# The feed-forward input product of a two-block transformer kernel by seven half-size block products instead of eight

**Trace summary.** How to read it: one execution, slowest core, us unless ns; L and a number is a source line. 1 busy time by engine, 2 the same in 40 slices (tenths; PEclk the granted TensorE clock), 3 DMA queues, 4 the chain that set the end, 5 groups by cost and what they waited for, 6 DMA issues and landing times.

```text
span 2871.7 us, 47547 instructions
## 1 busy us (share of the span) xinstructions
PE 2648.3 (92%) x20209; PEld 1306.7 (46%) x20209; DVE 799.7 (28%) x1566; ACT 429.1 (15%) x860; POOL 127.6 (4%) x188
## 2 busy tenths in 40 slices
PE   4999789885799999999999999689999998999999
PEld 2443577643244444444433333435556543444444
DVE  5422755424221211121211111424145212112100
ACT  1004114311111111111111110011134201000000
POOL 0000000000000101000100010300000000000000
PEclk8999789887799999999999999799999999999999
DMA  9420000004699999999999999751200111221100
GB/s 350 161 88 1 2 3 1 30 31 205 231 393 402 400 393 398 400 401 401 401 396 397 401 402 402 279 156 59 85 33 30 59 59 59 88 81 66 73 0 29
DMA packets 142356, 563.41 MB, mean 196 GB/s; under 512 B 14640, under 2 KB 47440, under 8 KB 92864
## 3 DMA queue, kind: packets, MB, share of 16 engines
q1 hardware_dynamic: 118608, 515.22, 46.2%
q0 software_dynamic: 12896, 36.48, 3.8%
q10 hardware_dynamic: 10768, 10.49, 1.3%
HBM read 545.37 MB, written 16.78 MB: 196 GB/s over the span
## 4 chain that ended last, share of the span: by engine, by line
PE 79%; DMA 8%; DVE 7%; issue 2%; SPq 2%; ACT 1%; POOL 0%; DVEq 0%; POOLq 0%; ACTq 0%
PE psum L1730 28%; PE psum L2074 18%; PE psum L2097 9%; DMA ring<-in_exp_w 6%; PE psum L2364 5%; PE psum L1825 2%; PE psum L1995 2%; PE psum L2290 2%; SPq L584 2%; DVE arena L1119 2%; PE psum L2267 1%; PE psum L1937 1%; PE psum L1736 1%; PE psum L2083 1%; PE psum L1963 1%
## 5 line engine op out<-in xcount | busy, mean ns | idle before, releaser
L2074 PE MATMUL psum<-ring,arena 128*32 128x512 f32 x6144 | 674.7, 596 | 6.6 <-DMA ring<-in_exp_w 5.6
L1730 PE MATMUL psum<-hT,ring 128*128 128x512 f32 x1456 | 642.4, 602 | 22.3 <-DVE hT L1084 12.7
L1730 PEld LDWEIGHTS psum<-hT,ring 128*128 128x128 f32 x1456 | 279.7, 193 | 369.6 <-issue 369.1
L2074 PEld LDWEIGHTS psum<-ring,arena 128*32 128x32 f32 x6144 | 192.7, 110 | 460.2 <-issue 418.1
L2097 PE MATMUL psum<-ring,arena 128*32 128x256 f32 x6144 | 338.2, 379 | 1.0 <-ACT arena L889 1.0
L2097 PEld LDWEIGHTS psum<-ring,arena 128*32 128x32 f32 x6144 | 196.6, 110 | 130.7 <-issue 1.1
L1451 DVE TENSOR_TENSOR arena<-psum,hT 128x768 f32<-128x768 f32 x32 | 30.7, 958 | 637.4 <-PE psum L2074 637.4
L2364 PE MATMUL psum<-arena,ring 128*128 128x512 f32 x352 | 151.3, 592 | 1.0 <-DVE arena L1068 1.0
L713 ACT ACTIVATE arena<-psum 128x512 f32<-128x512 f32 x74 | 43.5, 598 | 549.8 <-PE psum L1730 517.3
L885 ACT ACTIVATE arena<-arena 128x768 f32<-128x768 f32 x32 | 27.0, 843 | 629.6 <-DVE arena L1453 629.6
L2364 PEld LDWEIGHTS psum<-arena,ring 128*128 128x128 f32 x352 | 66.8, 190 | 85.6 <-issue 85.6
(11 more groups left out here) (363 smaller groups left out, 2313.9 us busy)
## 6 DMA issues: line engine op xcount, KB each, us to landing
ring<-in_exp_w SPq DMA_DIRECT2D x384, 1024.0 KB, 23.4
ring<-in_w_in SPq DMA_DIRECT2D x15, 2048.0 KB, 12.7
ring<-in_ada_w SPq DMA_DIRECT2D x12, 2048.0 KB, 19.5
ring<-in_w_ffn_in SPq DMA_DIRECT2D x22, 1024.0 KB, 7.7
expert_rows<-arena POOLq DMA_DIRECT2D x128, 96.0 KB, 6.0
ring<-in_w_ffn_out SPq DMA_DIRECT2D x5, 2048.0 KB, 7.6
hT<-in_exp_b ACTq DMA_DIRECT2D x128, 64.0 KB
ring<-in_w_out SPq DMA_DIRECT2D x2, 2048.0 KB, 8.1
```

The costliest lines, as they stand in the source:

```text
L1730: ins = mm(dst, l, r, start=(i == 0), stop=(i == len(parts) - 1))
L2074: ins = mm(bank[s][q * SG:(q + 1) * SG, :], XG[:, k, s * SG:(s + 1) * SG], w[:, q], start=(k == 0), stop=(k == KD - 1))
```

**Timings so far.**

| what | value |
|---|---|
| profiled execution | 2873.38 us; span in the profile 2871.7 us |
| TensorE busy | 2648.3 us, 92% of the span |
| VectorE, ScalarE, GpSimd busy | 799.7, 429.1, 127.6 us |
| chain that ended last | PE 79%, DMA 8%, DVE 7% of the span |
| 2414.7 to 2716 us (gate and up tiles) | PE busy 301.30 us of 301.30; DVE 57.61; ACT 28.28; POOL 0.00; granted clock 1.00; DMA share 0.21 |
| 2717 to 2870 us (output product) | PE busy 151.30 us of 153; DVE 5.51; granted clock 1.00 |
| last multiply of a gated tile to the first output matmul | 0.24 us |
| the norm of this layer, VectorE: reciprocal 2402.01 us, then eight instructions over `hT` | 5.39 us from 2405.40; TensorE starts at 2410.89 |
| VectorE add, both inputs 128x384, one from PSUM (L1266) | 552 ns |
| ScalarE copy or activation 128x384 from PSUM (L889) | 488 ns |

**Task.**

```python
D_FF = 2816
...
def causal_dwconv(u, w):
    s = u.shape[1]
    up = jnp.pad(u, ((0, 0), (CONV_K - 1, 0), (0, 0)))
    y = w[0] * up[:, 0:s]
    for k in range(1, CONV_K):
        y = y + w[k] * up[:, k:k + s]
    return y
...
        h = rmsnorm(x, norm2_g[l])
        gu = h @ w_ffn_in[l]                                        # (512, 1024) @ (1024, 5632)
        g = causal_dwconv(gu[..., :D_FF], ffn_conv_w[l]) + ffn_conv_b[l]
        x = x + (jax.nn.silu(g) * gu[..., D_FF:]) @ w_ffn_out[l]    # (512, 2816) @ (2816, 1024)
```

**Modification.** The 1024 input features are cut into two halves of four tiles, the tokens into two halves of 256, and the pair (gate tile m, up tile m) is the other direction of a 2 x 2 block product. Each pair is now made from seven products n = 1 to 7 of four matmuls each, 128x128 on 128x256, instead of two fills of eight on 128x512. Four of the products take sums or differences of the weights, and four those of the activations. The activation sums (`sum_h`, four instructions over 128x1024) are made once by VectorE after the norm. The weight sums (`sum_w`, four instructions over 128x512 for each m) are made by GpSimd, two buffers of them, so that `sum_w(m)` begins once product `(m-2, 3)` is filled.

Products 1, 6, 7 and 4 of a tile accumulate in one bank (0 or 1), and 5 and 3 in another (2 or 3); product 2 stands alone (6 or 7). ScalarE copies out the state after 1, after 6 and after 7, before TensorE adds the next product. VectorE adds product 2 to the first copy (gate, low tokens), the state after 3 to the second (gate, high tokens) and product 5 to the third (up, high tokens); the state after 4 is up, low tokens. The order of the products is that of `half_products`, with 4 and 3 of tile m-1 behind product 1 of tile m. The `fi` weights now use four of the six ring slots, as the other two hold the sums.

```diff
@@ -161,11 +161,20 @@
            ("ax", ("ax", 3)), ("ab", ("ab", 3)), ("wa", ("mg", KD - 1, 2)), (("mg", 2), ("mg", 3, 1)), (("mg", 3), ("mg", 7, 1)),
            ("wb", ("mg", KD - 1, 3))]
     out += [(("w_o", j), ("w_o", KD - 1)) for j in range(2)]
-    out += [(("fi", j), ("gu", 2 * j + 1, 1)) for j in range(KF // 2)]
+    out += [(("fi", j), ("gu", 2 * j + 1, 3)) for j in range(KF // 2)]
     out += [(("fo", j), None) for j in range(6)]
     return out
 
 
+def half_products():
+
+    out = [(0, 1), (1, 1), (0, 2), (1, 2), (0, 6), (0, 5), (0, 7), (1, 6), (0, 4), (0, 3), (1, 5), (1, 7)]
+    for m in range(2, KF):
+        out += [(m, 1), (m - 1, 4), (m - 1, 3), (m, 2), (m, 6), (m, 5), (m, 7)]
+    return out + [(KF - 1, 4), (KF - 1, 3)]
+
+
+HALF = T // 2
 PAIRS = 8 * NT
 LOOP_FILLS = [("ax", 3)] + [("ab", c) for c in range(4)] + [("mg", m, 2) for m in range(KD)]
 
@@ -225,7 +234,9 @@
     fixed.update({("mg", m, 1): 6 + m % 2 for m in range(KD)})
     fixed.update({("mg", m, 3): 2 + m % 2 for m in range(KD)})
     keys += [("w_o", m) for m in range(KD)]
-    keys += [("gu", m, i) for m in range(KF) for i in range(2)]
+    keys += [("gu", m, n) for m, n in half_products()]
+    for m in range(KF):
+        fixed.update({("gu", m, n): {2: 6, 3: 2, 5: 2}.get(n, 0) + m % 2 for n in range(1, 8)})
     fixed.update({("kkb", c): 4 + c for c in range(4)})
     for t in range(NT):
         fixed["yT", t] = fixed["oT", t] = t % 2
@@ -447,6 +458,13 @@
         mix2 = lambda m: A(20 + m)
         gate2 = lambda m: A(16 + m % 4)
         actT = lambda m: A(m)
+        first_sum = lambda m: A(28)[:, m % 2 * HALF:(m % 2 + 1) * HALF]
+        second_sum = lambda m: A(29)[:, m % 2 * HALF:(m % 2 + 1) * HALF]
+        third_sum = lambda m: A(30)[:, m % 2 * HALF:(m % 2 + 1) * HALF]
+        late_up = lambda m: A(31)[:, m % 2 * HALF:(m % 2 + 1) * HALF]
+        h_sum = lambda i: R(32 + 2 * i, 2).rearrange("p (k t) -> p k t", k=4)
+        h_part = lambda k, t: hT[:, 4 * k:4 * k + 4, t * HALF:(t + 1) * HALF]
+        w_sum = lambda m, i: R(40 + 4 * (m % 2) + i).rearrange("p (k n) -> p k n", k=4)
         nsa_gate = attn[:, 0:96].rearrange("p (t g) -> p t g", t=NT)
         nmax = attn[:, 96:160]
         psum_ = attn[:, 160:224]
@@ -475,9 +493,16 @@
         place2, total = {}, [16 * sum(v == s for v in slot_of.values()) for s in range(SLOTS)]
         last_in = {}
         before = {}
+        last_product = ("gu",) + half_products()[-1]
         for n, (name, reader) in enumerate(chunks2):
 
             s = n % SLOTS
+            if name[0] == "fi":
+                s = (2 + name[1]) % 4
+            elif name[0] == "fo":
+                s = (1, 2, 3, 4, 5, 0)[name[1]]
+                if s in (4, 5):
+                    last_in[s] = last_product
             before[name] = last_in.get(s)
             last_in[s] = reader
             total[s] += 16 * (2 if name == "kc" or name[0] == "fi" else 1)
@@ -486,6 +511,10 @@
         def slot2(name, k, width):
             at = place2[name][0] * MAX_CHUNK
             return ring[:, at:at + k * width].rearrange("p (k n) -> p k n", k=k)
+
+        def w_part(m, k, f):
+            at = f * 256 + (m % 2) * P
+            return slot2(("fi", m // 2), KD, 512)[:, 4 * k:4 * k + 4, at:at + P]
 
         def loaded2(eng, name):
             eng.wait_ge(slot_in[place2[name][0]], place2[name][1])
@@ -697,6 +726,21 @@
             for j, name in enumerate(("cmp_k_w2_2", "cmp_v_w2_2")):
                 pool.dma_start(cmp_w2[j * HD:(j + 1) * HD, :], a[name][0]).then_inc(cw_in, 16)
 
+            def sum_w(m):
+
+                if m >= 2:
+                    pool.wait_ge(filled, plan.at["gu", m - 2, 3] + 1)
+                loaded2(pool, ("fi", m // 2))
+                pool.tensor_tensor(w_sum(m, 0), w_part(m, 0, 1), w_part(m, 1, 1), ALU.add).then_inc(sums_ready, 1)
+                pool.tensor_tensor(w_sum(m, 2), w_part(m, 0, 0), w_part(m, 0, 1), ALU.subtract).then_inc(sums_ready, 1)
+                pool.wait_ge(sums_ready, 4 * m + 1)
+                pool.tensor_tensor(w_sum(m, 1), w_sum(m, 0), w_part(m, 0, 0), ALU.subtract).then_inc(sums_ready, 1)
+                pool.wait_ge(sums_ready, 4 * m + 3)
+                pool.tensor_tensor(w_sum(m, 3), w_part(m, 1, 0), w_sum(m, 1), ALU.subtract).then_inc(sums_ready, 1)
+            pool.wait_ge(filled, plan.at["mg", KD - 1, 3] + 1)
+            for m in range(KF):
+                sum_w(m)
+
         @block.scalar
         def _(act):
             chained = [0]
@@ -1006,14 +1050,35 @@
                 tile_evacuated(act, ("w_o", k))
             squares(3)
             root(3)
-            for m in range(KF):
+            def keep(m, n, dst, reader):
+
                 if m >= 2:
-                    act.wait_ge(conv_ready, m - 1)
-                take(("gu", m, 0), A(22 + m % 2), ACT.Copy)
+                    tile_evacuated(act, ("gu", m - 2, reader))
+                key = ("gu", m, n)
+                take(key, dst, ACT.Copy, bank[plan.bank(key)][:, 0:HALF])
+
+            def silu(m):
                 act.wait_ge(conv_ready, m + 1)
                 if m >= 2:
-                    tile_evacuated(act, ("gu", m - 2, 1))
+                    tile_evacuated(act, ("gu", m - 2, 4))
                 act.activation(A(26 + m % 2), A(24 + m % 2), ACT.Silu).then_inc(silu_ready, 1)
+            keep(0, 1, first_sum(0), 2)
+            keep(1, 1, first_sum(1), 2)
+            keep(0, 6, second_sum(0), 3)
+            keep(0, 7, third_sum(0), 5)
+            keep(1, 6, second_sum(1), 3)
+            silu(0)
+            for m in range(1, KF):
+                keep(m, 7, third_sum(m), 5)
+                if m + 1 < KF:
+                    keep(m + 1, 1, first_sum(m + 1), 2)
+                    silu(m)
+                if m + 1 < KF:
+                    keep(m + 1, 6, second_sum(m + 1), 3)
+            tile_evacuated(act, ("gu", KF - 1, 2))
+            key = ("gu", KF - 1, 4)
+            take(key, first_sum(KF - 1), ACT.Copy, bank[plan.bank(key)][:, 0:HALF])
+            silu(KF - 1)
 
         @block.vector
         def _(dve):
@@ -1060,12 +1125,46 @@
                 else:
                     ins.then_inc(signal, 1)
 
+            def add_product(m, n, dst, kept):
+
+                key = ("gu", m, n)
+                b = plan.bank(key)
+                dve.wait_ge(filled, plan.at[key] + 1)
+                tile_evacuated(dve, ("gu", m, kept[1]))
+                dve.tensor_tensor(dst, kept[0], bank[b][:, 0:HALF], ALU.add).then_inc(evac[b], 1)
+
+            def gate_low(m):
+                add_product(m, 2, A(22 + m % 2)[:, 0:HALF], (first_sum(m), 1))
+
+            def gate_high(m):
+                add_product(m, 3, A(22 + m % 2)[:, HALF:T], (second_sum(m), 6))
+
+            def up_high(m):
+                add_product(m, 5, late_up(m), (third_sum(m), 7))
+
             def gated(m):
 
-                b = plan.bank(("gu", m, 1))
+                key = ("gu", m, 4)
+                b = plan.bank(key)
                 dve.wait_ge(silu_ready, m + 1)
-                dve.wait_ge(filled, plan.at["gu", m, 1] + 1)
-                dve.tensor_tensor(actT(m), A(26 + m % 2), bank[b][:, :], ALU.mult).then_inc(evac[b], 1)
+                tile_evacuated(dve, ("gu", m, 5))
+                dve.tensor_tensor(actT(m)[:, HALF:T], A(26 + m % 2)[:, HALF:T], late_up(m), ALU.mult)
+                if m == KF - 1:
+                    tile_evacuated(dve, key)
+                    dve.tensor_tensor(actT(m)[:, 0:HALF], A(26 + m % 2)[:, 0:HALF], first_sum(m), ALU.mult).then_inc(h_ready, 1)
+                else:
+                    dve.wait_ge(filled, plan.at[key] + 1)
+                    dve.tensor_tensor(actT(m)[:, 0:HALF], A(26 + m % 2)[:, 0:HALF], bank[b][:, 0:HALF], ALU.mult).then_inc(evac[b], 1)
+
+            def sum_h():
+
+                dve.wait_ge(h_ready, 4 * KD)
+                dve.tensor_tensor(h_sum(0), h_part(0, 1), h_part(0, 0), ALU.subtract).then_inc(h_ready, 1)
+                dve.tensor_tensor(h_sum(2), h_part(1, 1), h_part(0, 1), ALU.subtract).then_inc(h_ready, 1)
+                dve.wait_ge(h_ready, 4 * KD + 1)
+                dve.tensor_tensor(h_sum(1), h_part(1, 1), h_sum(0), ALU.subtract).then_inc(h_ready, 1)
+                dve.wait_ge(h_ready, 4 * KD + 3)
+                dve.tensor_tensor(h_sum(3), h_part(1, 0), h_sum(1), ALU.subtract).then_inc(h_ready, 1)
 
             def norm_plain(stage, name):
                 dve.wait_ge(rs_ready, stage + 1)
@@ -1696,14 +1795,22 @@
                 dve.wait_ge(filled, plan.at["w_o", m] + 1)
                 dve.tensor_tensor(xT[:, m, :], xT[:, m, :], bank[b][:, :], ALU.add).then_inc(evac[b], 1)
             norm_plain(3, "norm2_g_2")
+            sum_h()
+            gate_low(0)
+            gate_low(1)
+            up_high(0)
             for m in range(KF):
-                tile_evacuated(dve, ("gu", m, 0))
+                gate_high(m)
+                tile_evacuated(dve, ("gu", m, 2))
```

(51 more changed lines are left out.)

**Estimate beforehand.** The prediction took TensorE to bound the gate and up stage. From 2872 us it took 37 for the half-wide products and 3 for the earlier start, and added 4 for GpSimd: 2836 us, range 2823 to 2856.

**After the run.** The kernel needs nearly the same time, 0.44% less.

The changed kernel took 2857.59 us (median of 6, 2851.96 to 2862.89), the kernel before 2870.21 us (median of 6, 2864.82 to 2875.39). The ratio is 0.9956, with a 95% interval of 0.9937 to 0.9975: faster by 12.6 us, a third of what was forecast, and outside the range. The profiled execution took 2859.12 us, its span 2857.4 us, 14.3 us less than the span before.

The account below looks back on a forecast made before the run.

Parts of the forecast that it names:

- The seven half-wide products: TensorE, gate and up tiles: 1232 records of 0.2155 us, 265.5 us in all, weight load hidden, 37 us less.
- The earlier start: Start of the stage: TensorE starts on half of the norm, some 2.7 us earlier; activation sums hide behind four products.
- The chain from product 3 to the copy: From product (m, 3) through convolution and SiLU to TensorE's restart: 4.0 us against 5.2 us of products, fitting by 1.2 us.
- The allowance for GpSimd: Weight sums beside VectorE's convolution: one instruction waits for one sum, the chain still fits; 4 us allowed in all.
- the lower bound of 0.68 us: GpSimd's weight sums: no row prices them, so VectorE's 0.68 us for this shape was taken as the least.
- the unlikely case: Two convolution instructions wait for sums of twice the lower bound: chain over by about 1.5 us, 30 us in 20 tiles.
- a tile of 14 us: Strongest opposing case: GpSimd sums well over 3 us each, or holding up several convolution instructions; about 2880 us in all.

**Why the prediction was wrong.**

The measured 2857.6 us lies above the range of 2823 to 2856 us. The direction was right; the forecast gain of 36 us was nearly three times the measured 12.6.

**Main cause.** The four weight sums that GpSimd makes per tile start at the very product that releases the convolution on VectorE, and while they run VectorE's convolution takes 4.4 us (2520.68 to 2525.11) instead of 2.1. ScalarE's program has the SiLU of that tile ahead of a copy that TensorE needs, so the delay reaches TensorE, which then waits in 19 of the 22 tiles: 13.14 us per tile and not 12.08. With only the start of the sums moved four products later, the convolution was back at 0.55, 0.75 and 0.75 us, the stage fell from 294.5 to 270.6 us, and the kernel took 2835.7 us (ratio to before 0.9877, against 0.9956 for the change as it was made).

**The seven half-wide products: right.** The forecast was that 1232 records of 0.2155 us (265.5 us) replace 704 of 0.431 us, 37 us less, with the weight load hidden. With the sums moved, the stage was 270.6 us where it had been 306.3, which is 35.7 less, and a tile took 12.08 us where 56 records at 0.2155 make 12.07. The 5.1 us beyond 265.5 are, in the main, the beginning at a lower granted clock (0.78 over 2410 to 2420 us) and waits of 0.7, 0.5 and 0.8 us, the last of them before the first output matmul.

**The earlier start: right.** 2.7 us was forecast from starting on half of the norm; 2.6 us was measured, and the activation sums cost TensorE no wait.

**The chain from product 3 to the copy: right without disturbance.** The forecast followed the end of product 3, the gate sum, the convolution, the SiLU, the copy of the next tile's product 6 and the restart of TensorE at its product 7, and gave this 4.0 us. With the sums moved, the gate sum starts at 2512.26 us and the copy ends at 2516.16; with the forecast's 0.19 us for the matmul's end and about 0.06 for the two hand-overs that makes 4.15, within the 5.2 us of the three products that TensorE has to do meanwhile. Some 0.2 us of it is a term that the forecast left out: the copy also needs product 6 itself, and here it waited for that (2515.78) and not for the SiLU, which had ended at 2515.56. Undisturbed, the chain leaves 1 us to spare.

**The allowance for GpSimd: the step that failed.** I took as likeliest that one convolution instruction would wait for one sum, so that the chain would still fit, and allowed 4 us in all. I named two waits for longer sums (30 us) as possible and gave that little weight. Measured were 294.5 - 270.6 = 23.9 us: 19 x (13.14 - 12.08) = 20.1 us in the tiles, and 2.6 us in the first ones, where one wait fell from 3.3 to 0.7 us. The last 1.2 us lie where the granted clocks of the two runs differ: behind the wait of 3.3 us it was 0.83 over 2430 to 2440 us, against 1.00 in the run with the sums moved, and at the beginning it was the other way round (0.93 against 0.78 over 2410 to 2420 us). Two things were wrong in this step. The four sums follow one another almost without a gap, so they cover the convolution's 2.12 us even at the lower bound of 0.68 us each that I had set; a sum takes 1.27 us undisturbed, and the four take 6.0 us beside the convolution. And VectorE does not wait once; each of the three instructions takes about twice its time, 1.08, 1.64 and 1.64 us. The chain then took 2526.09 - 2520.14 + 0.19 = 6.1 us against 5.2 us of other work, and the spare microsecond was gone. The prediction had both halves in view, that the sums begin with the convolution and that the chain has only 1.2 us to spare, and should have taken the overlap with all three instructions as the likely case. The 30 us of the unlikely case came near the measured 23.9 by its size; the mechanism it assumed, two waits for whole sums, is not what the trace shows.

Two roundings of the prediction are small beside this: 704 x 0.431 - 265.5 is 37.9 us and not 37, and a tile of 14 us in the 22 tiles would have given about 2874 us by its own sum, where it says about 2880.

The order on ScalarE is the other half of the cause, as it lets VectorE's delay through to TensorE. With the copy put ahead of the SiLU and the sums left where they were, the convolution stayed at 1.03, 1.56 and 1.56 us, but the kernel took 2840.1 us (ratio 0.9896). Where the later sums took 23.9 us off the stage, the copy put ahead alone took 17.2 off (a stage of 277.3 us); both together gave 2830.4 us (0.9859), with the same stage time as the later sums alone (270.3 and 270.6 us).

The Trainium skill, "SBUF — State Buffer", section "Who interferes with whom", says that a VectorE instruction with two SBUF inputs contends with a GpSimd instruction that reads SBUF. The trace agrees beside the sums: the two-input convolution instructions went from 0.75 to 1.64 us, and the final two-input multiply over 128x256 from 0.43 to 0.71. It agrees only in part where one-input GpSimd multiplies, which read SBUF too, stood in place of the sums: the first two-input convolution instruction stayed at 0.75 us and the second went to 0.96. In "SBUF: two separate sides" the page has this as an exclusive lock for the whole instruction. The records do not fit that: VectorE's 0.75 us of work was done between 2521.80 and 2523.44, while GpSimd had an instruction under way until 2522.88 and another from 2522.85, so that waiting for the first one's end would have put VectorE's end at 2523.63 or later. Nor does the sum fit: four sums of 1.27 us and a convolution of 2.05 us, one at a time, would need some 7 us, and all of it was done in the 6.0 us from 2520.21 to 2526.23. The profile gives GpSimd's spans only roughly, but the measurement decides: as far as its records show, both engines were slowed, and neither was held for whole instructions.

**What to carry to other kernels.**

When work moves to GpSimd, ask at which moment it starts as well as whether it fits into the tile's time; here the same four instructions per tile cost 24 us in all where they start with VectorE's convolution and next to nothing where they start four products later. In an in-order engine, put what the bottleneck waits for ahead of what waits for a long chain: one line moved on ScalarE took TensorE's waits for its copies from 15.5 to 0.5 us although VectorE stayed slow. And where a chain fits by a margin (1.2 us here), size the disturbance of every instruction in it against that margin, since beyond it each tile pays in full.

**What the runs showed of the hardware.**

- GpSimd's two-input float32 add or subtraction over 128x512 takes 1.265 us undisturbed. Beside the convolution the first of four stayed at 1.27 us, though it overlaps the first convolution instruction, and the others took 1.45 to 1.71 us. Its one-input multiply over the same shape is no faster: 1.49 us undisturbed, and 1.48 to 1.69 us in all.
- The convolution's first instruction has one SBUF tensor and two per-partition scalars as inputs, and it too slowed beside GpSimd's two-input sums, from 0.55 to 1.03 us. Beside GpSimd's one-input multiplies it stayed at 0.55 us. VectorE's adds with one input from PSUM and one from SBUF stayed at 0.42 us beside the sums. Which port or condition does this was not tried further. The undisturbed 0.55 us is a fast pace: in the kernel before, the same kind of instruction (TENSOR_SCALAR, float32) with its tensor in PSUM took 0.69 us over 128x512, while with its tensor in SBUF it took 0.56 us over 128x768, where two-input instructions take 0.96.
- The convolution's two-input instructions lost little beside one-input GpSimd ones: 0.75 stayed 0.75 us for the first and became 0.96 for the second.
- Half-wide float32 matmuls with a new 128x128 weight load for each keep the pitch: 12.08 us for 56 records, 0.216 us each, half of the 0.431 us of full width (with the sums moved).
